# A decoder trunk with two mixture-of-experts layers: the first expert weights in memory that is dead by then, beside a ring of twelve slots

### What is the reference?

```python
for i in range(DEPTH):
    h = h + mix(rms_norm(h, norm_mix[i]))            # convolution or latent attention
    h = h + mem_cross_attention(rms_norm(h, norm_xa[i]), rms_norm(mem, norm_mem[i]), ...)
    h = h + hierarchical_moe(rms_norm(h, norm_ffn[i]), ...)
return rms_norm(h, final_norm)

def hierarchical_moe(h, ...):
    ...                                              # combine: 2 nonzero of 32 for each token
    for e in range(N_EXPERTS):                       # 32 experts
        he = jax.nn.silu(xt @ w_gate[e]) * (xt @ w_up[e])    # 1024 x 256 each
        y = y + combine[:, e:e + 1] * (he @ w_down[e])       # 256 x 1024
```

### What was edited?

The first units of each expert sweep, five in layer 0 and eight in layer 1, no longer go through the ring. Each is loaded into a place of its own (a "home") in memory whose last reader is done: the buffers `kv0` and `kv1`, parts of `scratch` (512 columns larger now) and `hT`. SyncE waits for that last reader ahead of the load, at a fixed place in its order of loads (`home_free`), and TensorE waits on a semaphore for each home. The ring goes on with the unit behind them: in layer 1 the twelve slots hold the units 9 to 20 of the sweep. The integer table `rope_i` now shares the memory of `slot_no_i`.

```diff
+    HOMES = (5, 8)
-    U_LATE = U_MOE0 + len(FIRST_UNITS)
+    U_LATE = U_MOE0 + len(FIRST_UNITS) - HOMES[0]
-    U_DOWN = U_MOE0 + 3 * E + LATE_KEYS
+    U_DOWN = U_MOE0 + 3 * E - HOMES[0] + LATE_KEYS
...
+            old = [view(kv0, 0, UNIT), view(kv0, UNIT, UNIT), view(scratch, 8448, UNIT)]
+            attended = [view(scratch, 2560, UNIT)]
+            routed_by = [hT[:, :, :].rearrange("p k t -> p (k t)")]
+            if l == 1:
+                old = old + [view(scratch, 6400, UNIT)]
+                attended = attended + [view(kv1, 0, UNIT), view(kv1, UNIT, UNIT)]
+            a.homes = old + attended + routed_by
+            b.homes = []
+            a.home_landed = [sem(f"home_landed{l}_{i}") for i in range(HOMES[l])]
...
-            def load_expert(s, what, group, slot):
+            def load_expert(s, what, group, slot, home=None):
...
+                if home is not None:
+                    sp.dma_start(s.homes[home], src).then_inc(s.home_landed[home], 16)
+                    return
                 sp.dma_start(dst, src).then_inc(s.landed[slot % RING], 16)
...
+            AT_HEADS = f"mo_{H // 2 - 1}"
+            home_free = [{3: [(0, f"xo0_{XH - 1}"), (1, f"xo0_{XH - 1}"), (2, f"cout_{NH - 1}_{TT - 1}"), (3, f"xo0_{XH - 1}")],
+                          12: [(4, "lg0")]},
+                         {0: [(0, AT_HEADS), (1, AT_HEADS), (2, AT_HEADS), (3, AT_HEADS)],
+                          8: [(5, f"xs1_{XH - 1}"), (4, f"xo1_{XH - 1}"), (6, f"xo1_{XH - 1}")], 12: [(7, "lg1")]}]
...
-                n1, first = len(FIRST_UNITS) + s.late, s.unit0
+                in_ring = FIRST_UNITS[len(s.homes):]
+                n1, first = len(in_ring) + s.late, s.unit0
...
-                for i, what in enumerate(FIRST_UNITS + late + TURN_UNITS[:RING]):
+                for i, what in enumerate(in_ring + late + TURN_UNITS[:RING] + [None]):
+                    for home, last in home_free[s.l].get(i, []) if s.homes else []:
+                        wait_filled(sp, last)
+                        load_expert(s, FIRST_UNITS[home], 0, 0, home)
+                    if what is None:
+                        break
...
-                                if k == 0:
+                                u = FIRST_UNITS.index((what, 0, e, half))
+                                if k == 0 and pl.part == "prologue" and u < len(s.homes):
+                                    pe.wait_ge(s.home_landed[u], 16)
+                                    w.append(view(s.homes[u], 0, KD, FF))
+                                elif k == 0:
                                     w.append(unit(landed((what, q, e, half)), KD, FF))
```

More of the change, by code:

```diff
@@ L339, in trunk @@
         kv1 = sb("kv1", [P, 4096])
-        scratch = sb("scratch", [P, 9984])
+        scratch = sb("scratch", [P, 10496])
         bcast_row = sb("bcast_row", [P, D])
@@ L357, in trunk @@
         rope_t = sb("rope_t", [P, 6, TT, ROPE // 2])
-        rope_i = sb("rope_i", [P, TT, ROPE // 2], I32)
+        rope_i = slot_no_i[:, :].rearrange("p (t r) -> p t r", t=TT)
         most = sb("most", [P, 2], I32)
@@ L456, in trunk @@
             a.late, b.late = LATE_KEYS if l == 0 else 0, 0
+            old = [view(kv0, 0, UNIT), view(kv0, UNIT, UNIT), view(scratch, 8448, UNIT)]
[6 more added lines that the diff above has]
+            b.homes = []
+            assert len(a.homes) == HOMES[l]
+            a.home_landed = [sem(f"home_landed{l}_{i}") for i in range(HOMES[l])]
             b.sem = {x: sem(f"more_{x}{l}") for x in ("filled",) + OWNERS}
@@ L560, in trunk @@
         for l in range(2):
-            behind = len(FIRST_UNITS) + sweeps[l][0].late
-            for part, units, u0 in (("prologue", FIRST_UNITS, 0), ("epilogue", EPILOGUE_UNITS, behind + (TURNS - 1) * GU)):
+            behind = len(FIRST_UNITS) - HOMES[l] + sweeps[l][0].late
+            for part, units, u0 in (("prologue", FIRST_UNITS[HOMES[l]:], 0), ("epilogue", EPILOGUE_UNITS, behind + (TURNS - 1) * GU)):
                 for u, what in enumerate(units):
@@ L690, in sweep @@
                         pl = Place(s, "prologue", repeat=repeat)
-                        used, count = unit_used(pl, FIRST_UNITS[i - RING])
+                        used, count = unit_used(pl, in_ring[i - RING])
                         sp.wait_ge(used, pl.value(count))
@@ L1708, in run_part @@
                 s = pl.s
-                behind = len(FIRST_UNITS) + s.late
-                at = {"prologue": 0, "turn": behind, "epilogue": behind + (TURNS - 1) * GU}[pl.part]
+                behind = len(FIRST_UNITS) - len(s.homes) + s.late
+                at = {"prologue": -len(s.homes), "turn": behind, "epilogue": behind + (TURNS - 1) * GU}[pl.part]
                 def filled(ins):
```

### Where does the old version spend its time?

How to read it: one execution, slowest core, us unless ns; L and a number is a source line. 1 busy time by engine, 2 the same in 40 slices (tenths; PEclk the granted TensorE clock), 3 DMA queues, 4 the chain that set the end, 5 groups by cost and what they waited for, 6 DMA issues and landing times.

```text
span 1014.5 us, 12987 instructions
## 1 busy us (share of the span) xinstructions
PE 850.9 (84%) x5174; PEld 528.2 (52%) x5174; DVE 331.3 (33%) x801; ACT 183.9 (18%) x445; POOL 36.9 (4%) x69
## 2 busy tenths in 40 slices
PE   4999979999999876768876898989997678776775
PEld 4888554685468442343424466458646434342342
DVE  2899973212231221122122246120323122221123
ACT  3300022211211100011012336320221110100002
POOL 3100000000000000000000006300000000000000
PEclk9999989999979988899888998999996998988898
DMA  8796441406428999999998450044040999999993
GB/s 276 214 348 216 135 135 48 164 0 249 163 86 357 400 420 422 422 422 422 421 406 321 140 192 1 21 166 135 32 165 2 414 421 421 423 421 423 421 422 155
DMA packets 75376, 264.27 MB, mean 260 GB/s; under 512 B 9104, under 2 KB 34706, under 8 KB 50750
## 3 DMA queue, kind: packets, MB, share of 16 engines
q1 hardware_dynamic: 75134, 262.91, 66.7%
q10 hardware_dynamic: 192, 0.68, 0.2%
HBM read 262.53 MB, written 1.05 MB: 260 GB/s over the span
## 4 chain that ended last, share of the span: by engine, by line
PE 51%; DMA 30%; DVE 14%; issue 1%; ACT 1%; SPq 1%; POOL 1%; POOLq 0%; DVEq 0%; ACTq 0%
DMA ring<-in_moe_w_down_dram 15%; PE bank L1574 14%; DMA ring<-in_moe_w_up_dram 14%; DVE scratch L1171 9%; PE bank L1562 7%; PE bank L1754 6%; PE bank L1789 5%; PE bank L1734 2%; PE bank L1798 2%; PE bank L1896 2%; PE bank L1674 1%; PE bank L1869 1%; PE bank L1651 1%; PE bank L1813 1%; PE bank L1917 1%
## 5 line engine op out<-in xcount | busy, mean ns | idle before, releaser
L1754 PE MATMUL bank<-ring,scratch 128*32 128x256 f32 x2048 | 151.7, 421 | 50.4 <-DMA ring<-in_moe_w_up_dram 40.8
L1754 PEld LDWEIGHTS bank<-ring,scratch 128*32 128x32 f32 x2048 | 74.9, 121 | 125.4 <-DMA ring<-in_moe_w_up_dram 55.8
L1789 PE MATMUL bank<-ring,scratch 128*32 128x512 f32 x512 | 73.4, 725 | 47.7 <-DMA ring<-in_moe_w_down_dram 39.1
L1574 PE MATMUL bank<-ring,hT 128*128 128x512 f32 x256 | 110.6, 592 | 0.0
L1171 DVE SCALAR_TENSOR_TENSOR scratch<-scratch,prmT 128x256 f32<-128x256 f32 x232 | 93.1, 477 | 0.0
L807 ACT ACTIVATE scratch<-bank 128x512 f32<-128x512 f32 (+3 forms) x86 | 44.7, 521 | 237.8 <-PE bank L1789 110.6
L1574 PEld LDWEIGHTS bank<-ring,hT 128*128 128x128 f32 x256 | 48.6, 190 | 59.6 <-issue 58.8
L1364 DVE TENSOR_TENSOR scratch<-scratch,bank 128x256 f32<-128x256 f32 x16 | 6.7, 421 | 206.0 <-ACT scratch L961 135.7
L1734 PE MATMUL bank<-scratch,xhat 128*128 128x128 f32 x512 | 65.8, 291 | 4.6 <-DVE scratch L1340 4.6
L1734 PEld LDWEIGHTS bank<-scratch,xhat 128*128 128x128 f32 x512 | 63.9, 205 | 10.9 <-issue 10.9
L1789 PEld LDWEIGHTS bank<-ring,scratch 128*32 128x32 f32 x512 | 19.4, 129 | 89.9 <-issue 79.5
(11 more groups left out here) (210 smaller groups left out, 855.3 us busy)
## 6 DMA issues: line engine op xcount, KB each, us to landing
ring<-in_moe_w_gate_dram SPq DMA_DIRECT2D x64, 1024.0 KB, 17.3
ring<-in_moe_w_up_dram SPq DMA_DIRECT2D x64, 1024.0 KB, 19.0
ring<-in_moe_w_down_dram SPq DMA_DIRECT2D x64, 1024.0 KB, 17.9
ring<-in_xa_wkv_dram SPq DMA_DIRECT2D x16, 1024.0 KB, 12.3
ring<-in_conv_w_in_dram SPq DMA_DIRECT2D x8, 1024.0 KB, 11.9
ring<-in_xa_wq_dram SPq DMA_DIRECT2D x8, 1024.0 KB, 8.6
ring<-in_xa_wo_dram SPq DMA_DIRECT2D x8, 1024.0 KB, 5.2
ring<-in_conv_w_out_dram SPq DMA_DIRECT2D x4, 1024.0 KB, 6.3
```

Of the source, the lines that this page charges most:

```text
L1574: ins = mm(b[:, :], lhsT=src[:, k, t * P:(t + 1) * P], rhs=unit(u0 + k // 4, 4, HALF)[:, k % 4, :], start=(k == 0), stop=(k == KD - 1))
L1754: ins = mm(b[e * SLOTS:(e + 1) * SLOTS, half * FF:(half + 1) * FF], lhsT=xg[:, k, q * QUAD + e, :], rhs=w[e][:, k, :], start=(half == k == ...
L1789: ins = mm(bs[f][e * SLOTS:(e + 1) * SLOTS, :], lhsT=hmidT[:, c, e * SLOTS:(e + 1) * SLOTS], rhs=w[e][:, c, f * HALF:(f + 1) * HALF], star ...
```

### How long did it take before?

| what | before |
| --- | --- |
| time, median of 3 runs | 1009.77 us (1008.97 to 1011.32) |
| the profiled execution: its own time | 1016.32 us |
| the profiled execution: span in the trace | 1014.5 us |
| busy share of the span | PE 84%, PEld 52%, DVE 33%, ACT 18%, POOL 4% |
| granted TensorE clock, mean | 0.922 |
| moved by DMA | 264.27 MB, mean 260 GB/s |
| rate from 350 to 500 us (sweep of layer 0) | 422 GB/s, DMA share 1.01 |
| rate from 800 to 950 us (sweep of layer 1) | 421 to 422 GB/s, DMA share 1.01 |
| rate from 730 to 740, 760 to 770 and 770 to 780 us | 0, 2 and 2 GB/s |
| chain that ended last, by engine | PE 51%, DMA 30%, DVE 14% |

### What happened to the run time?

Run time went down by 0.7%.

| | before | after |
| --- | --- | --- |
| median, 8 runs each, same chip | 1011.14 us (1008.97 to 1012.79) | 1004.66 us (1000.58 to 1007.06) |
| ratio, 95% interval | | 0.993 (0.991 to 0.9951) |
| profiled execution, span | 1014.5 us | 1002.5 us |

The account below looks back on a forecast made before the run. The weight stream was taken to pace both expert sweeps. Layer 1's last landing was to come 7.6 us earlier and layer 0 to gain nothing: 1009.8 - 7.6 = 1002.2 us, range 999.0 to 1006.0.

Parts of the forecast that it names:

- The weight stream bounds both sweeps: In both expert sweeps, TensorE waits again and again for a 1 MB unit, so the weight stream sets the pace.
- 2.53 us a unit: In layer 1's sweep, the 84 units between restart and last landing take 212.6 us, 2.53 us each.
- The later restart: In layer 1 the stream restarts only with the second product's gate half, at 797.7, 12.7 us later; net gain 7.6 us.
- No gain in layer 0: In layer 0 five homes gain nothing: 22 units are in by the second product's gate half either way.
- the slots of the two late keys: In layer 0 these slots, free only within L1813 (13.98 us), hold five loads back until the second product's gate half.
- Waits in the one load queue: Waits for dead memory could hold units the first products need; 5 us per sweep would leave 1012 us; given little.
- The time: Whole changed kernel: 1002.2 us, range 999.0 to 1006.0; chances 0.89 faster, 0.07 same, 0.04 slower.

### Why was the prediction right, and where it was off?

**The main cause.** In layer 1 eight more units of 1 MB are in memory, in homes of their own, when the sweep of the experts starts, worth about 20 us of a weight stream that doesn't rest once it has restarted; but the first gate and up product now uses only homes and frees no ring slot, so the stream restarts 12.9 us later. What is left is 7 us: 1004.66 us against 1011.14 us, ratio 0.993 (0.991 to 0.9951), and 6.9 us in the traces of the sweep. Both terms were measured apart. With no homes, and the restart held to the same moment, the kernel took 1024.4 us, 13.4 us above the kernel before. Between that kernel and the changed one the sweep of layer 1 differs by 229.52 - 209.31 = 20.2 us (19.9 us to the last landing).

**The weight stream bounds both sweeps.** Right. The stretches of 50 us inside the sweeps move 421 to 422 GB/s at a DMA share of 1.01 before and after, and in layer 1 a restart delayed by 12.7 us lengthened the sweep by 13.3 us. In layer 0 no delay was tried.

**2.53 us a unit.** Right within 2%. It came from dividing the stretch of the kernel before by its 84 units, and so takes in a start and an end that are paid once; at 422 GB/s a unit of 1.049 MB takes 2.49 us. Eight units are 20.2 us by the one and 19.9 us by the other, and 19.9 to 20.2 us were measured.

**The later restart.** The stream was to restart with the gate half of the second product, 16.3 us after the first product's start; the load instruction is at 16.55 us. The step that decides the size, that early units don't pay in full because the ring slots behind them come free later, was right. With four homes instead of eight, where half as many units come early but the stream restarts 9 us sooner, the kernel took 1004.02 us, ratio 0.9922 (0.9895 to 0.9949), the same as eight within the noise; a gain in proportion to the homes would have been 0.9962. In the traces four homes bring the last landing 5.3 us forward and eight 6.9 us.

**No gain in layer 0.** Right in the result, wrong in one detail. With homes in layer 0 alone the kernel took 1009.52 us against 1009.97 us, ratio 0.9994 (0.9974 to 1.0014); with homes in layer 1 alone it had the full gain, ratio 0.9929 (0.9909 to 0.9949). The reason given, that 22 units are in by the gate half of the second product either way, also holds: with and without homes SyncE issues the last of the 22 loads 24.66 us after the first product's start, and the next ones, into the slots of the second product's gate half, 28.9 us after it. The five homes of layer 0 only let the queue rest earlier: 202 GB/s from 320 to 330 us, where it had been 422. The detail is the slots of the two late keys, which were to hold five of these loads back. They hold back two, issued 17.75 and 24.66 us after the first product's start in both kernels; the other three go out with the first product's up slots, 7.1 to 8.0 us after its start.

**Waits in the one load queue.** The way to the other side was that the waits for dead memory would hold back needed loads. It didn't happen. The last home of layer 1 is issued at 761.80 us, 15 us before the first product at 776.38. From the last down product of layer 0 to the first product of layer 1 it took 252.86 us in the changed kernel, 255.20 us before, 255.04 us with no homes and a late restart, and 254.87 us with homes in layer 1 alone. In layer 0 the first product starts at 298.72 us with homes there alone, and at 298.67 us in the kernel with homes in layer 1 alone.

**The time.** 1002.2 us was forecast and 1004.66 measured. 1.4 us of this is the starting point: the runs beside the changed kernel put the kernel before at 1011.14 us, not at 1009.77. The rest, 1.1 us, is less than the runs of one kernel spread (6.5 us for the changed one). The two profiled executions show 12.0 us between their spans, and read without a third trace that would look like a gain beyond the sum. 6.9 us of it lie in the sweep of layer 1 and 5.1 us ahead of it: 1.9 us ahead of the sweep of layer 0, 0.9 us in it and 2.3 us between the sweeps. The first part can't be put down to the homes, as kernels with and without homes in layer 0 start its sweep within 0.8 us of each other (298.67 to 299.44 us in the four other traces). The profiled execution of before was late there (303.12 us), with a lower granted clock in parts, 0.77 against 0.93 from 275 to 300 us. It took 1016.32 us, 5 us above the median of its kernel. The 2.3 us are open: in both traces with eight homes in layer 1 the granted clock in the last 32 us ahead of the first product was 0.68, in the four others 0.63, and from 114 to 94 us ahead of it 1.00 against 0.91. So a part of the gain may lie there and not in the sweep; one trace of each kernel can't tell that from chance, and with homes in layer 1 alone the way from sweep to sweep was hardly shorter as a whole (254.87 us).

### What carries over to other kernels?

When a stream of loads sets the pace, don't count the units in memory at the start. Take a moment from which on the stream rests neither with nor without the added memory, and count the units loaded by then. In layer 1 that moment is the late restart: 20 units with eight homes, against the 12 of the ring and the 12.9 / 2.53 = 5 that the old stream has loaded meanwhile, so 3 units or 7 us are gained. The count can't pass the units consumed by then plus the places of the ring. Memory added for the first units alone delays the moment at which the ring gives back its first slot, and this delay is the price; where the old ring is full at that moment anyway, as in layer 0 with 22 units either way, homes pay nothing. Before crediting a difference of two single traces, measure the stretch that the change touches from a mark just ahead of it, and compare the marks with a third trace.

### What did the runs show of the hardware?

A stream doesn't stop at its full rate. In the kernel before, the last unit lands at 997.61 us. The stretches ahead of it (columns as in the stretches above):

```profile
994.00:995.00 1.00, 1.00 (x4) 0.46 (x3) 0.69 (x1) 0.00 (x0) 0.00 (x0) 1.00 1.00 418
995.00:996.00 1.00, 1.00 (x4) 0.49 (x3) 0.71 (x2) 0.00 (x0) 0.00 (x0) 1.00 0.49 205
996.00:997.00 1.00, 1.00 (x4) 0.39 (x2) 0.83 (x2) 0.00 (x0) 0.00 (x0) 1.00 0.33 139
997.00:997.60 0.60, 0.02 (x1) 0.00 (x0) 0.52 (x1) 0.38 (x1) 0.00 (x0) 1.00 0.00 0
```

For its last 2 us the stream keeps only a half to a third of the DMA engines' time busy, and the last packets end about 0.5 us ahead of the landing. In the changed kernel it is the same: 410, 205 and 98 GB/s in the three microseconds from 982 us on, none from 985.2 us on, and the landing at 985.55 us. The Trainium skill (DMA: Bandwidth & Descriptors, Anatomy of one DMA — SWDGE (gpsimd) path) puts a fixed cost of about 2.0 us on a transfer issued from GpSimd, most of it the confirmation that the last byte has landed. These loads are issued by SyncE, and here about 0.5 us pass from the last packets to the landing. In a stream that doesn't rest, this wait and the thin end are paid once, and not with each of the 84 units, as 1.049 MB at 422 GB/s take 2.49 us of the 2.53 us a unit.

The rate itself was 421 to 422 GB/s over the stretches of 50 us in both layers; while homes were loaded it was 428 GB/s (650 to 654 us). The Trainium skill (DMA: Bandwidth & Descriptors, Where 436 GB/s comes from) derives a ceiling of 435 GB/s from the ports of the on-chip memory; the long stretches come to 97% of it.

The clock follows the waits. In the kernel with no homes and a late restart TensorE waits for the late units from 793.1 us on, and the granted clock goes from 1.00 (2.4 GHz) to 0.50 (1.2 GHz):

```profile
794.00:796.00 2.00, 0.00 (x0) 0.00 (x0) 0.00 (x0) 0.00 (x0) 0.00 (x0) 0.99 0.88 279
796.00:798.00 2.00, 0.06 (x1) 0.06 (x2) 0.00 (x0) 0.00 (x0) 0.00 (x0) 0.50 0.99 414
```

A down product of 32 matmuls took 5.8 to 6.5 us behind such a wait and 3.64 us otherwise. As long as the product is followed by another wait for the stream, the 2.2 to 2.9 us lost should only shorten that wait; this is read from the chains and wasn't tried. At the end of the sweep with four homes no wait for a load was left to take them up: the last down product started 1.2 us after its weights had landed.
